# A mixer and expert-retrieval step: every eighth table transfer cast in the first pass instead of every fourth

**Trace summary.** How to read it: one execution, slowest core, us unless ns; L and a number is a source line. 1 busy time by engine, 2 the same in 40 slices (tenths; PEclk the granted TensorE clock), 3 DMA queues, 4 the chain that set the end, 5 groups by cost and what they waited for, 6 DMA issues and landing times.

```text
span 3098.0 us, 44175 instructions; the slowest of 8 cores (3065.3 to 3098.0 us)
## 1 busy us (share of the span) xinstructions
PE 2589.8 (84%) x13049; PEld 1210.9 (39%) x13049; DVE 1964.6 (63%) x5576; ACT 934.8 (30%) x1552; POOL 282.2 (9%) x373
## 2 busy tenths in 40 slices
PE   5976743665346799999999999999999999999997
PEld 1322322322224344444444444444444444444443
DVE  1034341699998478997477899837789973533334
ACT  2115523224435112444211244421124442211111
POOL 1122330221310000000000000000000000000000
PEclk8996666786668899999999999999999999999998
DMA  8998987787543977999976566776556777766662
GB/s 246 190 156 123 130 146 151 150 122 119 101 133 134 250 220 186 240 246 267 250 223 195 157 220 205 246 226 214 184 173 206 225 235 220 231 193 197 195 191 91
DMA packets 243287, 587.49 MB, mean 190 GB/s; under 512 B 14640, under 2 KB 148432, under 8 KB 212464
## 3 DMA queue, kind: packets, MB, share of 16 engines
q1 hardware_dynamic: 203488, 415.47, 45.0%
q0 software_dynamic: 39568, 169.20, 26.9%
HBM read 560.30 MB, written 158.37 MB: 232 GB/s over the span
## 4 chain that ended last, share of the span: by engine, by line
PE 56%; DVE 22%; DMA 10%; issue 8%; ACT 2%; POOL 1%; DVEq 1%; SPq 0%; ACTq 0%; POOLq 0%
PE pp_psX L1484 21%; PE pp_psY L1495 21%; DVE sb_hotB L1683 3%; DVE sb_hotB L1686 3%; PE pp_psS L1451 3%; PE pp_psW L490 3%; PE pp_psX L741 2%; DVE sb_acc L1708 2%; PE pp_psW L1473 2%; DMA sb_wr<-w_in 1%; DVE sb_P L1695 1%; PE pp_psY L858 1%; DVE sb_eq L1650 1%; DVE sb_eq L1656 1%; DVE sb_eq L1643 1%
## 5 line engine op out<-in xcount | busy, mean ns | idle before, releaser
L1484 PE MATMUL pp_psX<-sb_h2T,sb_U 128*128 128x512 bf16 x4096 | 976.1, 382 | 24.3 <-DMA sb_U<-u_scr 24.1
L1495 PE MATMUL pp_psY<-sb_V,sb_P 128*128 128x512 bf16 x4096 | 967.0, 379 | 6.9 <-DVE sb_acc L1708 2.9
L1538 ACT ACTIVATE sb_gl<-pp_psX 128x512 bf16<-128x512 f32 x512 | 305.6, 597 | 1201.6 <-PE pp_psX L1484 1195.6
L1484 PEld LDWEIGHTS pp_psX<-sb_h2T,sb_U 128*128 128x128 bf16 x4096 | 394.7, 98 | 470.3 <-issue 38.6
L1495 PEld LDWEIGHTS pp_psY<-sb_V,sb_P 128*128 128x128 bf16 x4096 | 390.9, 98 | 452.6 <-issue 16.1
L1695 DVE TENSOR_TENSOR sb_P<-sb_gl,sb_Wc 128x512 bf16<-128x512 bf16 x512 | 216.6, 423 | 543.7 <-ACT sb_gl L1538 395.7
L1708 DVE TENSOR_TENSOR sb_acc<-pp_psY,sb_acc 128x512 f32<-128x512 f32 x480 | 330.1, 688 | 116.5 <-PE pp_psY L1495 116.3
L1530 ACT ACTIVATE sb_Wst<-pp_psW 128x512 bf16<-128x512 f32 x512 | 299.6, 595 | 312.7 <-PE pp_psW L1473 311.7
L1473 PE MATMUL pp_psW<-sb_hotA,sb_hotB 128*128 128x128 bf16 x2048 | 207.1, 227 | 57.7 <-DVE sb_hotB L1686 46.9
L1473 PEld LDWEIGHTS pp_psW<-sb_hotA,sb_hotB 128*128 128x128 bf16 x2048 | 158.0, 101 | 175.4 <-issue 88.3
L1686 DVE TENSOR_TENSOR sb_hotB<-sb_hotB,sb_ijgT 128x1024 bf16<-128x1024 bf16 x256 | 197.6, 772 | 0.0
(11 more groups left out here) (183 smaller groups left out, 2213.8 us busy)
## 6 DMA issues: line engine op xcount, KB each, us to landing
sb_U<-u_scr SPq DMA_DIRECT2D x240, 512.0 KB, 5.8
sb_V<-v_scr SPq DMA_DIRECT2D x120, 1024.0 KB, 6.1
gate_scr<-sb_Wst POOLq DMA_DIRECT2D x64, 1024.0 KB, 8.9
sb_Wc<-gate_scr SPq DMA_DIRECT2D x64, 1024.0 KB, 12.3
sb_wm<-w_mod SPq DMA_DIRECT2D x12, 2048.0 KB
u_scr<-peer_ut POOLq DMA_DIRECT2D x48, 512.0 KB, 16.0
v_scr<-peer_vt POOLq DMA_DIRECT2D x48, 512.0 KB, 14.1
sb_wk<-wk_scr SPq DMA_DIRECT2D x16, 1024.0 KB, 10.9
```

Source lines behind the costliest of these rows:

```text
L1484: mm = pe.matmul(psX[n % 2][:], lhsT=U[n // 2 % NU][:, n % 2, kc, :], rhs=h2T[g % 2][:, kc, :], start=(kc == 0), stop=(kc == KC - 1))
L1495: mm = pe.matmul(psY[n % 2], lhsT=P[ch % 2][:, b, k * 128:(k + 1) * 128], rhs=V[(2 * ch + half) % 3][:, b, :], start=(b == 0), stop=(b == ...
L1538: S.then_inc(act.activation(out=gl[n % 3][:], in_=psX[n % 2][:], func=AF.Gelu_apprx_tanh), "gelu", n)
```

**Timings so far.**

| what | value |
|---|---|
| median of 3 runs (lowest, highest) | 3107.45 us (3099.32, 3115.03) |
| the profiled execution's own time | 3099.08 us |
| its span, slowest core (core 3); spans of all cores | 3098.0 us; 3065.3 to 3098.0 us |
| TensorE busy over the span | 2589.8 us (84%) |
| TensorE busy, 0 to 950 us (mixer) | 576.7 us of 950, granted clock 0.75, DMA share 0.79 |
| TensorE busy, 1010 to 1150 us | 121.3 us of 140, DMA share 0.86 |
| TensorE busy, 1150 to 1720 us (rest of the first pass, start of the second) | 540.9 us of 570, granted clock 0.99, DMA share 0.82 |
| background cast transfers (L593) | 48 of U and 48 of V, 512 KB written each, issued 70.3 to 894.7 us |
| cast-on-load transfers in the first pass | 16 of U (512 KB) and 8 of V (1,024 KB) |

**Computes.**

```python
def retrieve(xb):
    q = jnp.einsum('td,dhq->thq', xb, w_query)
    ...                                   # scores, top-16 of 128 x 128 keys per head: eid, g
    u = jnp.take(u_tab, eid, axis=0)
    act = jax.nn.gelu(jnp.einsum('td,thkd->thk', xb, u).astype(jnp.float32))
    vv = jnp.take(v_tab, eid, axis=0)
    return jnp.einsum('thk,thkd->td', (g * act).astype(vv.dtype), vv)
```

**Modification.** Both predicates that choose the transfers cast in the first pass now take one in eight. The list of background transfers leaves out what these predicates choose, so it grows by the same pieces: from 48 to 56 transfers for each table, spread over the same planned stretch. The first pass has 8 cast-on-load transfers of U and 4 of V, each with its store, in place of 16 and 8; the others become plain bfloat16 loads issued by SyncE.

```diff
-CAST_U = lambda p: 0 <= p < NBLK // 2 and p % 4 == 3
-CAST_V = lambda i: 0 <= i < 2 * NCH and i % 4 == 3
+CAST_U = lambda p: 0 <= p < NBLK // 2 and p % 8 == 7
+CAST_V = lambda i: 0 <= i < 2 * NCH and i % 8 == 7
```

**After the run.** The kernel now needs 0.53% more time.

The change makes the kernel slower by half a per cent: 3127.41 us median of 12 runs against 3110.95 us for the kernel before. Runs in which the cores of a die were granted a lower clock, three of each twelve, are left out of every comparison here; the medians of the others are 3123.25 and 3107.45 us, and their ratio is 1.0053 with a 95% interval of 1.0034 to 1.0071. That is +16.5 us of 3110.95 us (10.6 to 22.1). The profiled execution took 3123.25 us, its slowest core (core 2) 3122.1 us, the cores 3084.9 to 3122.1 us.

The account below looks back on a forecast made before the run. It took TensorE to set the first pass's time, while the mixer's transfers share DMA engines with the added ones. From 3107 us, about 11 us added and 5 us removed gave 3113 us, range 3094 to 3133 us.

Parts of the forecast that it names:

- The step on what bounds the first pass: First pass: TensorE sets the time, busy 540.9 of 570 us; the first load's 16.6 us wait for U stays.
- The step on the passes' gain: First pass: removed casts give back at most 7.5 us of TensorE's waits for U; 5 us taken.
- the one from DMA share to mixer time: Mixer: 16 added transfers cost about 56 us of all sixteen engines, share up 7%, so about 11 us added.
- the four largest waits: Mixer: the four largest waits for DMA, summing to 100 us, of which 7% or 7 us would be added.
- the proportion: Mixer: the DMA share rises by 7%, so the four largest waits grow by 7%, which is 7 us.
- its 4 us: Mixer: shorter waits, and loads that now slip past their need, may add 4 us.
- The way to the other side: Mixer's first 600 us: transfers queue behind extra pieces, half of 56 us shows, 3130 us; slower by over 0.5%: chance 0.27.
- The 16 us that it gave to the mixer's transfers: Mixer, first 600 us: its own transfers take 16 us and more, and queue behind the extra pieces.
- two wrong terms: Mixer and first pass: about 11 us added by background transfers, 5 us removed by fewer casts.

**Why the prediction was right in its direction and wrong in its sizes.**

**The main cause.** The kernel became slower by 16.5 us since 16 more table transfers of 512 KB run in the background of the mixer, in stretches where its DMA engines were nearly full already. They delayed the weights and activations that the mixer waits for: the passes over the tables began 34.6 us later (1009.2 to 1043.8 us in the mean of the cores), and won back only 14.5 us. With these transfers added alone, and the passes as before, the kernel took 3152 us against 3112. With the same transfers moved to the end of the mixer, where the engines have room, it took 3109 and 3115 us, no more than before.

**The step on what bounds the first pass held.** TensorE sets its time, and the very first load after the mixer (16.6 us on the slowest core) stayed, at 16.7 us.

**The step on the passes' gain was too small.** It took 5 us, and at most 7.5, from TensorE's own waits for U on the slowest core. The passes gained 14.5 us, 12.3 of them in the first. With the rarer casts alone, and the background as before, they gained 12.8 us and the kernel 11. Two things were missing. That core was one of the better ones: behind the first load TensorE waited for U 7.5 us there and 9.7 us in the mean of the cores (2.9 to 15.6), of which the change left 1.6. And the waits for U are not all that a late transfer costs: waits for the routing weights fell by 1.8 us, and the same matmuls took 3.0 us less, with 8.1 us less of the first pass at the clock's lower level of 1.2 GHz. The loads were late since SyncE issues every table load in order, and waits for a cast before it stores it. On one core it stood 219.5 us behind casts of U in the first pass, and 105.0 us after the change. Leaving out only the store and SyncE's wait for half of the casts, with the casts kept, shortened the passes by 9.1 us.

**The step that failed most is the one from DMA share to mixer time.** It was: 56 us of all engines' work, the share up by 7%, hence 7% of the four largest waits, 7 us, and 4 us for all shorter ones; 11 us in all. The mixer lost 34.6 us. The work was under-sized first. GpSimd's queue took 56.3% of the engines in the first 1000 us before and 64.0% after, in the mean of the cores: some 76 us more and not 56. The packet records divide it. The casts go in packets of 4 KB, and the 2,048 added ones took 66 us, as a cast costs more for its MB than the average of the queue (7.6 us against 6.7 before). The 12,672 packets of that size that were there before grew from 497 to 517 ns each, 16 us more; the rest of the queue took 6 us less. Then the proportion failed. The four largest waits grew from 83.1 to 97.6 us in the mean of the cores, by 17% and not by 7%. Three small ones that the sum put into its 4 us, for the mixer's projection and query weights, grew from 14.2 to 35.9 us. From 204 to 420 us the share could rise only from 0.87 to 1.00; the work beyond that had to wait or push other transfers back.

**The way to the other side, half of the added work showing as time, was nearer to what happened.** It had the mixer's transfers wait behind the added ones in engines that are nearly full, and gave 3130 us; measured were 3127.41. The mixer lost 34.6 us for some 76 us of added work, a little under half, and 42.8 us for 90 us with the added transfers alone. The 16 us that it gave to the mixer's transfers was the landing time of a background cast; the mixer's loads of w_in took 14.0 us in the mean of the cores, and 17.3 after. The close number is in part luck, since this way too took 28 us of loss and 5 us of gain for 34.6 and 14.5. The forecast was 3113 us, in a range of 3094 to 3133 us and too small a difference to call, with the best chance on less than 0.5% either way; measured was +0.53%, with an interval (0.34 to 0.71%) that leaves both sides of that bound open. That the range held was luck: two wrong terms leaned against each other, +34.6 - 14.5 = +20.1 in the mean of the cores, where +11 - 5 was said.

**What the delay goes through.** It is not mainly the issue: 16 extra transfers of 16 KB each left the passes' begin at 1018.8 us, within the spread of kernels with none (1009.2 to 1020.8). It is not mainly the cast: 16 plain copies with two thirds of the bytes moved kept two thirds or more of the delay (1040.8 us, against 1052.0 with casts). It does not need GpSimd's queue: the same copies issued by SyncE, though closer together at the end, delayed GpSimd's weight loads about as much (16.9 us to land, 14.0 before). The Trainium skill says in "DMA: Bandwidth & Descriptors", section "Queues, rings and completion order", that each DMA engine takes the queues that have work in turn, a packet at a time. The trace agrees in so far as transfers on one queue delayed loads on the other, from 14.0 to 16.9 us. Whether the engines themselves or the memory behind them are the limit is not separated by these runs.

**What stays open.** The cost alone (+40 us) and the gain alone (-11 us) do not add to the +16.5 us of both. The begin of the passes varies by 11 us between kernels with the same background, and nothing here explains that.

**What to carry to other kernels.**

In this kernel, work moved into the background was cheap only in a stretch where the DMA engines had room (a share of 0.53 before), and even there it cost some 9 us: read the share stretch by stretch, and place the extra transfers there, rather than spread them evenly. Where the share came to 1.00, about half of the added engine time showed as delay (34.6 us for 76, 42.8 us for 90), and more of it in small waits of the stage than in the largest. A queue that issues loads in order and waits for a slow transfer delays the loads behind it. What that costs is to be read on all cores, and not only as waits: in the first pass a quarter of the gain came as shorter matmuls, with less time at the lower clock.

**What was not expected of the hardware.**

In every trace one core of each neighbouring pair (0 and 1, 2 and 3, 4 and 5, 6 and 7) begins its passes late. Before, the gaps in the four pairs were 14.6, 29.8, 26.9 and 19.3 us; after, 27.2, 25.8, 26.2 and 24.9 us. Which core of a pair is late changes between executions: cores 1, 3, 5, 7 before, and 1, 2, 4, 7 after. All cores run the same program on inputs of the same size, and the slowest core sets the time, so half of such a gap is paid beyond the mean of the pair. What sets the gap is open. The Trainium skill says in "HBM Reference", section "Specifications (TRN2)", that the two cores of a pair share one memory's bandwidth. A gap within pairs fits that, but no run here tests it.

A full DMA share went with a low figure for the rate: in the stretch with a share of 1.00 the view gives 126 GB/s, and in the first 204 us, mostly large loads of float32 weights, 208 GB/s with a share of 0.94. Much of this is how a cast is counted: its packets stand in the view with the 512 KB that it writes, though it reads 1 MB. Packets of that size made up 78 of the 126 GB/s and 37 of the 208. So the bytes read came to at least 204 and 245 GB/s, an estimate from these packet counts.
